# First expert item: four of the eight row blocks of w_up as plain fp32 products

## The diff under test

The first item (item 0) is taken out of the loop. Its row blocks 0 to 3 are multiplied as plain fp32, weights and x unsplit, one product per block and bank; blocks 4 to 7 keep the three products. TensorE issues the bias products of the four banks before the transposes of x. ScalarE rounds block 4 first, then evacuates the transposed x (blocks 0 to 3 as fp32, blocks 4 to 7 rounded), and VectorE takes the rest of blocks 4 to 7 alone. Blocks 0 to 3 are neither rounded nor is their rest taken. The product for the token indices of item 1 comes after all four plain blocks and not after the second block. Semaphore counts are raised to fit.

```diff
@@ -65,6 +65,7 @@
 AHEAD = 2
 PIECES = U_PIECES + 4
 SLOT = (0, 2, 1, 3, 0, 4, 1, 2, 0, 3, 1, 4)
+FIRST_NATIVE = 4
 
 
 class Map:
@@ -1138,7 +1139,9 @@
             m.at, m.end = moe_at, late_at
             WH4_AT = yp_at + 4 * (4 * S + 3 * D)
             xs_at = m.at
+            xs_at = m.at
             xh = m.take("x_rounded", [P, U_PIECES, P], F32R)
+            first_xt = m.take("first_x", [P, FIRST_NATIVE, P], F32, at=xs_at)
             xl = m.take("x_rest", [P, U_PIECES, P], F32R)
             xg = m.take("xg", [P, KT, SLOTS], F32, at=xs_at)
             gl_at = m.at
@@ -1238,7 +1241,7 @@
             def by_width(eng, ends, narrow, item):
 
                 last_narrow = eng.value_load(nit[0:1, NCLS + 1:], min_val=1, max_val=MAX_ITEMS)
-                with eng.Fori(0, last_narrow) as i:
+                with eng.Fori(1, last_narrow) as i:
                     narrow(i, 1)
                 with eng.Fori(last_narrow, ends[0]) as i:
                     narrow(i, 2)
@@ -1375,7 +1378,7 @@
                 pool.sem_inc(s_sd, 1)
                 gather(0)
                 pool.wait_ge(s_bt, 1)
-                pool.wait_ge(s_ub, U_PIECES + 2)
+                pool.wait_ge(s_ub, U_PIECES + FIRST_NATIVE + 2)
                 pool.memset(hid[:, :, P:], 0.0).then_inc(s_zy, 1)
                 pool.memset(yr[1][:], 0.0).then_inc(s_zy, 1)
                 pool.memset(sel[:, :, SLOTS:], 0.0).then_inc(s_zy, 1)
@@ -1564,10 +1567,10 @@
                                 last.then_inc(s_ye, 2)
                         last.then_inc(s_eva, 1)
 
-                def narrow(i, blocks):
+                def narrow(i, blocks, rounded=AHEAD):
                     if blocks == 2:
                         act.wait_ge(s_zy, 5)
-                    for j in range(AHEAD, U_PIECES + 1):
+                    for j in range(rounded, U_PIECES + 1):
                         round_piece(i, j)
                     act.wait_ge(s_pd, i * NCH + 2)
                     select_down(i)
@@ -1609,11 +1612,15 @@
                     act.wait_ge(s_as[q], 16 * NT // 4)
                 act.wait_ge(s_gs, 16)
                 act.wait_ge(s_rl, NT)
-                for j in range(AHEAD):
-                    round_piece(0, j)
+                act.sem_inc(s_ua, FIRST_NATIVE)
                 act.wait_ge(s_bt, 1)
                 select_up(0)
-                x_narrow(0)
+                round_piece(0, FIRST_NATIVE)
+                act.wait_ge(s_xt, 2)
+                act.activation(first_xt[:], psum[4][:].rearrange("p (k t) -> p k t", k=4), ACT.Copy).then_inc(s_xe[0], 1)
+                act.wait_ge(s_xt, 4)
+                act.activation(xh[:, FIRST_NATIVE:, :], psum[5][:].rearrange("p (k t) -> p k t", k=4), ACT.Copy).then_inc(s_xe[0], 1)
+                narrow(0, 1, FIRST_NATIVE + 1)
                 by_width(act, ends, narrow, item)
                 for i in range(NT):
                     act.wait_ge(s_fl[i // 4], 64)
@@ -1773,7 +1780,7 @@
                     dve.sem_inc(s_bt, 1)
 
 
-                dve.sem_inc(s_ub, U_PIECES)
+                dve.sem_inc(s_ub, U_PIECES + FIRST_NATIVE)
                 dve.sem_inc(s_wb, 8)
                 dve.sem_inc(s_cur, 1)
                 dve.sem_inc(s_hf, 1)
@@ -1889,16 +1896,16 @@
                     dve.tensor_tensor(ul[:, h, :], psum[6 + part][:].rearrange("p (k t) -> p k t", k=4),
                                       uh[:, h, :].bitcast(F32), ALU.subtract).then_inc(s_ul, 1)
 
-                def narrow(i, blocks):
+                def narrow(i, blocks, first=False):
                     if blocks == 2:
                         dve.wait_ge(s_zy, 5)
                     position_col(i + 1, blocks, 1)
                     dve.wait_ge(s_ix, i + 1)
                     dve.tensor_copy(ixm[:], ixn[:]).then_inc(s_pc, 1)
-                    piece_rest(i, 2)
-                    piece_rest(i, 3)
+                    for j in range(FIRST_NATIVE if first else 2, FIRST_NATIVE + 2 if first else 4):
+                        piece_rest(i, j)
                     index(i + 1, blocks)
-                    for j in range(4, U_PIECES):
+                    for j in range(FIRST_NATIVE + 2 if first else 4, U_PIECES):
                         piece_rest(i, j)
                     dve.wait_ge(s_sd, i + 1)
                     dve.wait_ge(s_ye, 4 * i + 1)
@@ -1935,11 +1942,12 @@
                 dve.wait_ge(s_rw[0], 16)
                 dve.wait_ge(s_gn, 1)
                 dve.tensor_copy(gn[:, 0:1], rows[0][:, bass.ds(e + D, 1)]).then_inc(s_gn, 1)
-                piece_rest(0, 0)
-                x_rest(0)
-                piece_rest(0, 1)
+                dve.wait_ge(s_xe[0], 2)
+                dve.tensor_tensor(xl[:, FIRST_NATIVE:, :], psum[5][:].rearrange("p (k t) -> p k t", k=4),
+                                  xh[:, FIRST_NATIVE:, :].bitcast(F32), ALU.subtract).then_inc(s_xe[1], 2)
                 dve.wait_ge(s_rw[1], 16)
                 dve.wait_ge(s_bs, 1)
+                narrow(0, 1, first=True)
 
                 def item(i, w, blocks):
                     e = dve.value_load(tab[0:1, bass.ds(i, 1)], min_val=0, max_val=NE - 1)
@@ -2202,25 +2210,50 @@
                             last = up(bank, xh[:, j, :], piece_of(raw_r, j)[1][:, n_of(bank)], stop=(k == KT - 1))
                         return last
 
-                    pe.wait_ge(s_bs, 2 * i + 1)
-                    pe.wait_ge(s_xe[0], 2 * i + 1)
-                    pe.wait_ge(s_xe[1], 2 * i + 1)
-                    for banks in ((1, 3), (0, 2)):
-                        for bank in banks:
+                    def native_rows():
+                        pe.wait_ge(s_bs, 1)
+                        for bank in range(4):
                             if bank % 2 == 0:
-                                pe.wait_ge(s_eva, 2 * i + 1 + bank // 2)
+                                pe.wait_ge(s_eva, 1 + bank // 2)
                             bias(bank)
-                        for k in range(2):
-                            last = up_rounded(k, *banks)
-                            if banks == (0, 2):
-                                last.then_inc(s_fr, 1)
-                    up_rest(0, 0, 1, 2, 3)
-                    up_rest(1, 0, 1, 2, 3).then_inc(s_pd, 1)
-                    index_product(i + 1, blocks)
-                    up_rounded(2, 0, 1, 2, 3).then_inc(s_fr, 1)
-                    up_rounded(3, 0, 1, 2, 3).then_inc(s_fr, 1)
-                    up_rest(2, 0, 1, 2, 3)
-                    up_rest(3, 0, 1, 2, 3).then_inc(s_pd, 1)
+                        pe.wait_ge(s_rw[0], 16)
+                        pe.wait_ge(s_ix, 1)
+                        x_narrow(0)
+                        pe.wait_ge(s_xe[0], 1)
+                        for k in range(FIRST_NATIVE):
+                            if k % 2 == 0:
+                                pe.wait_ge(s_raw[k // 2], 16)
+                            for bank in range(4):
+                                last = up(bank, first_xt[:, k, :], rows_of(raw[k // 2], 2)[:, k % 2, n_of(bank)])
+                            if k % 2 == 1:
+                                last.then_inc(s_pd, 1)
+                        index_product(1, 1)
+
+                    def rounded_rows():
+                        pe.wait_ge(s_bs, 2 * i + 1)
+                        pe.wait_ge(s_xe[0], 2 * i + 1)
+                        pe.wait_ge(s_xe[1], 2 * i + 1)
+                        for banks in ((1, 3), (0, 2)):
+                            for bank in banks:
+                                if bank % 2 == 0:
+                                    pe.wait_ge(s_eva, 2 * i + 1 + bank // 2)
+                                bias(bank)
+                            for k in range(2):
+                                last = up_rounded(k, *banks)
+                                if banks == (0, 2):
+                                    last.then_inc(s_fr, 1)
+                        up_rest(0, 0, 1, 2, 3)
+                        up_rest(1, 0, 1, 2, 3).then_inc(s_pd, 1)
+                        index_product(i + 1, blocks)
+                        up_rounded(2, 0, 1, 2, 3).then_inc(s_fr, 1)
+                        up_rounded(3, 0, 1, 2, 3).then_inc(s_fr, 1)
+                        up_rest(2, 0, 1, 2, 3)
+                        up_rest(3, 0, 1, 2, 3).then_inc(s_pd, 1)
+
+                    if first:
+                        native_rows()
+                    else:
+                        rounded_rows()
 
                     pe.wait_ge(s_xe[0], 2 * i + 2)
                     pe.wait_ge(s_xe[1], 2 * i + 2)
@@ -2302,10 +2335,7 @@
                 pe.wait_ge(s_tb, 1)
                 ends = class_ends(pe)
                 n_items = ends[-1]
-                pe.wait_ge(s_rw[0], 16)
-                pe.wait_ge(s_ix, 1)
-                pe.sem_inc(s_fr, PIECES)
-                x_narrow(0)
+                pe.sem_inc(s_fr, PIECES + FIRST_NATIVE)
                 pe.wait_ge(s_bt, 1)
 
                 def item(i, w, blocks):
```

## The program it belongs to

```python
x_glu, x_lin = a[..., :1024], a[..., 1024:]       # a = xb @ w_up[e] + b_up[e], w_up[e] is 1024 x 2048
h = min(x_glu, 7) * sigmoid(1.702 * x_glu) * (clip(x_lin, -7, 7) + 1)
y = h @ w_down[e] + b_down[e]                     # w_down[e] is 1024 x 1024
out[token] += gate * y                            # for each of the four experts of a token
```

## The kernel as it stood

| | before |
|---|---|
| median of three runs | 1912.79 us |
| the profiled execution | 1913.18 us, its span 1911.1 us |
| TensorE busy | 1836.1 us (96%) |
| VectorE busy | 1157.6 us (61%) |
| ScalarE busy | 884.4 us (46%) |
| chain that ended last | TensorE 92%, VectorE 3%, DMA 2% |
| mean granted clock of TensorE | 0.986 |

### One profiled run, no edit

How to read it: one execution, slowest core, us unless ns; L and a number is a source line. 1 busy time by engine, 2 the same in 40 slices (tenths; PEclk the granted TensorE clock), 3 DMA queues, 4 the chain that set the end, 5 groups by cost and what they waited for, 6 DMA issues and landing times.

```text
span 1911.1 us, 33247 instructions
## 1 busy us (share of the span) xinstructions
PE 1836.1 (96%) x12118; PEld 1549.0 (81%) x12118; DVE 1157.6 (61%) x1695; ACT 884.4 (46%) x1212; POOL 255.2 (13%) x220
## 2 busy tenths in 40 slices
PE   7999998998699999999999999999999999999995
PEld 6777777787487888888888788888888889999884
DVE  5343376424799999999999844444444443434446
ACT  4312376423677767777777533333333232323224
POOL 0001000000212222221221201111011111111100
PEclk9999999999799999999999999999999999999998
DMA  5224791232899999999999978888888888878773
GB/s 199 73 83 138 195 249 46 87 120 90 332 407 378 362 351 379 360 362 375 368 375 353 366 251 287 287 288 287 283 282 283 285 289 290 279 257 278 257 252 149
DMA packets 176285, 507.98 MB, mean 266 GB/s; under 512 B 13732, under 2 KB 14372, under 8 KB 159774
## 3 DMA queue, kind: packets, MB, share of 16 engines
q1 hardware_dynamic: 158830, 456.85, 65.2%
q0 software_dynamic: 16272, 48.11, 8.9%
q10 hardware_dynamic: 1120, 2.16, 0.4%
HBM read 469.29 MB, written 46.33 MB: 270 GB/s over the span
## 4 chain that ended last, share of the span: by engine, by line
PE 92%; DVE 3%; DMA 2%; issue 1%; ACT 1%; DVEq 0%; POOL 0%; SPq 0%; ACTq 0%; POOLq 0%
PE ps L2124 26%; PE ps L2185 18%; PE ps L2266 6%; PE ps L2160 3%; PE ps L2273 3%; PE ps L2167 3%; PE ps L2134 3%; PE ps L2161 3%; PE ps L688 2%; PE ps L690 2%; PE ps L689 2%; PE ps L995 2%; PE ps L2010 2%; PE ps L1025 2%; PE ps L2106 2%; PE ps L2012 2%
## 5 line engine op out<-in xcount | busy, mean ns | idle before, releaser
L2124 PE MATMUL ps<-xg,weights 128*128 128x132 f32 (+4 forms) x4096 | 503.7, 285 | 2.5 <-DVE xg L1263 0.8
L2124 PEld LDWEIGHTS ps<-xg,weights 128*128 128x128 f32 x4096 | 497.5, 190 | 9.0 <-issue 9.0
L1867 DVE TENSOR_TENSOR weights_r<-weights,w_rounded 128x2048 fp32r<-128x2048 f32 x192 | 432.3, 2285 | 3.8 <-ACT w_rounded L1521 3.5
L1521 ACT ACTIVATE w_rounded<-weights 128x2048 fp32r<-128x2048 f32 x192 | 359.4, 1920 | 57.1 <-DVE weights_r L1867 30.0
L1395 POOL DMA_INDIRECT acc_d<-y_rows,row_index_now x62 | 111.3, 1796 | 802.6 <-ACT y_rows L1505 435.5
L1815 DVE TENSOR_TENSOR weights_r<-weights,w_down_rounded 128x1024 fp32r<-128x1024 f32 x128 | 148.1, 1219 | 28.9 <-PE ps L2138 28.9
L1371 POOL DMA_INDIRECT xg_rows<-h2g_d,row_index_next x64 | 107.1, 1674 | 336.0 <-DVE row_index_next L1798 202.2
L2185 PE MATMUL ps<-w_rounded,x_rounded 128*128 128x512 f32 x512 | 151.1, 397 | 0.0
L2185 PE MATMUL ps<-w_rounded,x_rest 128*128 128x512 f32 x512 | 148.5, 392 | 0.0
L1829 DVE TENSOR_SCALAR glu<-ps,b_up_t 128x132 f32<-128x132 f32 (+4 forms) x128 | 37.9, 358 | 174.2 <-PE ps L2124 174.2
L2185 PE MATMUL ps<-weights_r,x_rounded 128*128 128x512 f32 x512 | 129.9, 396 | 0.0
(11 more groups left out here) (318 smaller groups left out, 2863.2 us busy)
## 6 DMA issues: line engine op xcount, KB each, us to landing
weights<-in_w_up SPq DMA_DIRECT2D x128, 2048.0 KB, 10.2
weights<-in_w_down SPq DMA_DIRECT2D x64, 2048.0 KB, 15.2
weights<-in_w_in SPq DMA_DIRECT2D x3, 2048.0 KB, 8.7
xt<-in_x SPq DMA_DIRECT2D x8, 512.0 KB, 4.0
qk_d<-stage_rounded SPq DMA_DIRECT2D x16, 256.0 KB, 2.5
qk_d<-stage_rest SPq DMA_DIRECT2D x16, 256.0 KB, 2.9
q_stack<-qk_d SPq DMA_DIRECT2D x16, 256.0 KB
weights<-in_w_out SPq DMA_DIRECT2D x2, 2048.0 KB, 22.9
```

Source lines behind the costliest of these rows:

```text
L1521: ins = act.activation(wh[SLOT[j]][:], src, ACT.Copy)
L1867: ins = dve.tensor_tensor(piece_of(raw_r, j)[1], piece_of(raw, j)[1], wh[SLOT[j]][:].bitcast(F32), ALU.subtract)
L2124: last = pe.matmul(o, raw[c][:, k, t * P:(t + 1) * P], xg[:, k, 0:w], start=(k == 0), stop=(k == KT - 1))
```

## Timing with the edit

| | before | after |
|---|---|---|
| median | 1912.47 us | 1923.23 us |
| lowest to highest | 1911.34 to 1914.35 us | 1922.9 to 1926.36 us |
| the profiled execution | 1913.18 us | 1922.9 us |

The account below looks back on a forecast made before the run. TensorE was taken to bound the expert stage. Block 4 beginning 11.8 us late, less 1.4 us of vanished waits, gave +10.4 us: 1923.2 us forecast, eight in ten between 1919.5 and 1926.5; slower by over 0.2% at 0.93.

Parts of the forecast that it names:

- x held back behind a wait for weights: Item 0: ScalarE's rounding of block 4 waits for chunk 2, delaying x's evacuation; TensorE idles from about 494.1 to 507.8 us.
- The size of the plain products: Item 0, blocks 0 to 3: sixteen plain products at 0.87 us each in one dense run, 13.9 us on TensorE.
- The clock: Plain products after TensorE's idle stretch: the clock is low again, worth 2 us.
- The sum: First item: block 4 begins 11.8 us late, less 1.4 us of waits that go away, +10.4 us.
- 0.4 us for the token-index product: TensorE, ahead of block 4 in item 0: the index product adds 0.4 us to block 4's start.
- small waits: Behind block 4's start: the 0.75 us wait for the hidden rows and some 0.6 us of small ones go away.
- Handed on whole?: Items after the first: TensorE, busy 37.98 of 38.00 us, hands on the first item's whole loss or gain.
- the transfer queue would be full: Item 1's transfers are asked for later, but the queue is full until then and stays ahead.
- Its way to the other side: Chunk 2 early, evacuation not waiting: plain products start at 494.5, end near 510.5; kernel about 1909.5 us.

## Afterwards

### Why the prediction was right

The forecast was 1923.2 us and slower; the kernel took 1923.23.

**The cause: x held back behind a wait for weights.** The prediction said that ScalarE, with the rounding of block 4 put ahead of the evacuation of x, would wait for the third chunk of w_up and keep x from TensorE until about 507.8 us in the trace. It was 508.06: ScalarE idled 13.94 us, TensorE 12.53, of which 4.15 were there before the change. Two runs show that this is the cause of the measured slowdown. The same wait put alone into the kernel before, with all products split as they were, cost 8.5 us (1921.07 against 1912.61). And the changed kernel with x evacuated before that rounding took 1916.36 us, 6.9 of the 10.8 us back; what was left there was mainly a second wait that the first had covered, TensorE's 4.31 us for the gathered rows of item 1 and slow products behind it. With that gather made early too, item 1 started 0.54 us earlier in the trace than before the change, with all sixteen plain products in place. But the median of that kernel was 1915.11 us, still 2.3 us above the kernel before (ratio 1.0017, interval 1.0007 to 1.0027), and its trace is of one of its fastest executions. Where these 2.3 us lie is open, and the plain products are not cleared of them.

**In program order, and no other.** ScalarE did the evacuation at 507.43 us though its input was complete at 495.5. The Trainium skill, "TensorE: Matmul & The Clock Gate", section "Step-by-step: what each phase is for", says that TensorE alone reorders, and only its weight loads. By that rule nothing could overtake ScalarE's wait, and the trace agrees with its 12 us.

**The size of the plain products.** The prediction took 0.87 us each, 13.9 us for sixteen. At full clock they took 14.15 us with x evacuated first, and 14.00 with TensorE kept busy. So 48 split products at 0.23 us are 11 us of TensorE, and their sixteen plain replacements 14, 3 us more at full clock. The kernel before did not run this stretch at full clock (0.51 for its first 3.9 us) and had the four bias products in it, and took 14.08 us from its first product there to block 4; with x evacuated first the plain products took 14.19 us to the same point. They also could start 3.4 us sooner, 10.09 us after the first token-index product against 13.51, since x then waits for no rounding and for no rest of x. The Trainium skill, "FP8 and Floating Point Precision", section "TensorE Precision Notes", counts four passes through the array for true fp32; the trace fits that, if a product with rounded operands makes one pass, which no run here shows: a plain product takes 0.875 us against 0.23 us, 3.8 times as long.

**The clock.** The prediction put 2 us on the 1.2 GHz level after the idle stretch. The granted clock was 0.50 from 508 to 512 us. With 54 extra products in the hole, whose result nothing reads, it was 1.00 there and the plain products took 14.00 us in place of 16.49: 2.5 us, and the kernel took 1920.86 us. A run with 40 such products left 4.27 us of idling, had the clock at 0.88 behind it and gained nothing (1925.03 us).

**The sum.** From the first token-index product to the plain products the forecast had 23.0 us, and it was 22.79; from there to block 4 it had 16.3 us, and it was 16.53, with 0.5 us more for the low clock than forecast and next to nothing in place of 0.4 us for the token-index product. Block 4 began 11.73 us late (forecast 11.8), and 1.28 us of small waits went away up to the start of item 1 (forecast 1.4). That leaves +10.45 us there, forecast +10.4.

**Handed on whole?** Nearly. The prediction said that a TensorE busy for 37.98 of 38.00 us gives nothing back. At a token-index product behind the sixteen narrow items (1111.42 us before, 1121.35 after) the difference was 9.42 us, so 1.0 us had been given back: the kernel before waited 1.16 us in its item 2 for gathered rows, and the changed one did not. That wait was in the trace of the kernel before and was left out of the sum:

```profile
600.43 0.74 PE L2173 MATMUL ps<-ident,xg_rows 128*128 128x128 f32 x5 [1.16 <-DMA xg_rows<-h2g_d,row_index_next]
```

The spans differ by 10.0 us, 0.5 of them from ahead of the stage, and the medians by 10.8; the exact agreement with the forecast is in part luck.

**What the prediction had wrong beside the sum.** It said that the transfer queue would be full until item 1's chunks were asked for. That held for the first of them, asked for at 517.85 us with the transfers' share at 1.01 to 1.03 around it, and not for the later ones: from 524 to 538 us the share was 0.66 (229 GB/s), and from 534 to 536 us 0.02. No wait of TensorE came of it. Its way to the other side, 1909.5 us if chunk 2 came early enough not to hold x back, was not run as such: no run had the chunk early. With x not held back by evacuating it first, the kernel took 1916.36 us, mainly for the late gather, and 1915.11 with the gather early, where TensorE waits 2.8 us for weights that are just arriving. The prediction had neither of these waits. Before the change the transfers' share was 1.00 to 1.04 from 506 to 530 us, in the first item; so work taken off VectorE and ScalarE has little to gain there behind block 4. Whether work taken off TensorE would gain was not tried.

### What to carry to other kernels

Before putting an instruction that waits for a late transfer ahead of a short one that another engine needs, compare when what each waits for lands: the engine's list is a queue, and here that order alone cost 7 to 8.5 us (6.9 less with it mended, 8.5 more with such a wait put into the kernel before). Find the stage's own limit before moving work off an engine: VectorE is busy for 36.2 of 38 us in later items, but from block 4 on the first item is paced by arriving weights, and the rounding and rests taken off ScalarE and VectorE there bought nothing in any kernel measured: the best took 1915.11 us against 1912.83. When a long wait is taken out, look for the next one that it covered (here the gather of the next item's rows) before counting the gain.

### What was not expected of the hardware

Adding 54 useless products to a wait made the kernel no slower and by the medians 2.4 us faster (1920.86 against 1923.23, with overlapping intervals; in the traces item 1 starts 1.5 us earlier), with the clock at 1.00 for the work behind. With 4.27 us of idling left behind 40 such products the clock of the next stretch was down again (0.88 over 12 us). The landing of the same chunk moved by 1.3 us between traces of kernels that ask for it within 0.3 us of each other (20.3 us after the first index product with the wait added to the kernel before, 21.6 with x evacuated first).
